# Reordering norm, routing and shared products ahead of the expert loop of a hybrid decoder layer

## The edit

VectorE normalizes the eighth tile before it chooses for the fifth, where it chose first; the placing of tiles 4 and 5 moves behind that norm too. ScalarE takes the eighth tile's square root ahead of copying the seventh tile's transposes. TensorE transposes the eighth tile ahead of the first shared product, and routers and counts stand between pieces of two, six or eight of the shared products' eight steps. The first sum of the shared expert on VectorE moves behind the table's arithmetic. On SyncE two loads of down weights (1 MB each) move from between the stores of the shared rows to behind the first two gathers.

```diff
 SyncE
             for t in range(NU):
-                if t == 2:
-                    sp.wait_ge(s_gu_done, NU)
-                    load_down(2, 2)
-                    load_down(3, 3)
...
             for k in range(2):
                 sp.wait_ge(gathered[k], 16)
+            load_down(2, 2)
+            load_down(3, 3)
             load_up(2, 2)
 TensorE
-            def shared_up(t, part=None):
+            def shared_up(t, ks=range(KD)):
...
-            counts(NT - 4)
+            turn_x1(NT - 1)
             pe.wait_ge(e_in, EARLY_LOADS)
             pe.wait_ge(s_gu_in, 32)
             pe.wait_ge(pre_read, NT - 1)
-            shared_up(0)
+            shared_up(0, range(0, 2))
+            counts(NT - 4)
+            shared_up(0, range(2, KD))
             router(NT - 2)
-            turn_x1(NT - 1)
-            shared_up(1, 0)
             counts(NT - 3)
             router(NT - 1)
-            shared_up(1, 1)
+            shared_up(1, range(0, 6))
             counts(NT - 2)
-            shared_up(2, 0)
+            shared_up(1, range(6, KD))
             shared_turn(0)
-            shared_up(2, 1)
+            shared_up(2, range(0, 6))
+            counts(NT - 1)
+            shared_up(2, range(6, KD))
             shared_down(0)
-            counts(NT - 1)
             shared_turn(1)
 ScalarE
-                if t:
+                if 0 < t < NT - 1:
                     x1_turned(t - 1)
...
+            x1_turned(NT - 2)
             scored_rows(NT - 3)
+            x1_turned(NT - 1)
             scored_rows(NT - 2)
-            x1_turned(NT - 1)
             scored_rows(NT - 1)
 VectorE
-                if t >= 3:
+                if 3 <= t < NT - 1:
                     put(t - 3)
-                if t >= 2:
+                if 2 <= t < NT - 2:
                     chosen(t - 2)
...
+            chosen(NT - 4)
+            put(NT - 4)
+            chosen(NT - 3)
+            put(NT - 3)
             chosen(NT - 2)
-            put(NT - 3)
             shared_hidden(0)
+            put(NT - 2)
             chosen(NT - 1)
-            put(NT - 2)
             shared_hidden(1)
             put(NT - 1)
             shared_hidden(2)
-            shared_sum(0)
...
             dve.scalar_tensor_tensor(ek[:, 1:2], ...).then_inc(ek_done, 1)
+            shared_sum(0)
             dve.wait_ge(tab_done, 1)
```

More of the change, by code:

```diff
@@ L1729, in rows_out @@
                 ins.then_inc(mix_done, 1)
-            def shared_up(t, part=None):
+            def shared_up(t, ks=range(KD)):
                 s = t % 2
-                if t >= 2 and part != 1:
+                if t >= 2 and 0 in ks:
                     pe.wait_ge(s_silu, t - 1)
-                for k in range(KD) if part is None else range(4 * part, 4 * part + 4):
+                for k in ks:
                     ins = pe.matmul(bank[s][:, :], turned_x1(t)[:, k, :], (s_gu if t <= NU else tail_gu)[:, k, :], start=k == 0,
                                     stop=k == KD - 1)
-                if part != 0:
+                if KD - 1 in ks:
                     ins.then_inc(s_gu_done, 1)
```

## The program it belongs to

```python
mix = token_mixer(...)                       # ends with merged @ w_out
x = layer_norm(ALPHA * x + mix, g1, b1)      # 1024 tokens x 1024

scores = sigmoid(x @ router_w.T)             # 64 experts
biased = scores + router_b
grp = top_k(biased.reshape(n, 8, 8), 2)[0].sum(-1)
emask = experts of the 4 best groups
eidx = top_k(where(emask, biased, NEG_INF), 6)
gate = scores[eidx] / sum * 2.5
# tokens are sorted by expert, each expert's list padded to blocks of 128
for each block (tokens tok, expert e):
    y = (silu(x[tok] @ wg[e]) * (x[tok] @ wu[e])) @ wd[e]
    routed[tok] += gate * y
shared = (silu(x @ sh_wg) * (x @ sh_wu)) @ sh_wd
x = layer_norm(ALPHA * x + routed + shared, g2, b2)
```

## The kernel as it stood

| | |
|---|---|
| time, median of 3 runs | 2014.35 us (2011.2 to 2014.96) |
| profiled execution | 2022.36 us, span 2020.5 us |
| TensorE matmul busy | 1961.8 us (97%) |
| VectorE busy | 1348.7 us (67%) |
| ScalarE busy | 928.7 us (46%) |
| GpSimd busy | 630.5 us (31%) |
| chain that ended last | PE 30%, DMA 14%, DVE 2%, issue 2% |

### Its profile

The page is one execution under the profiler, slowest core; times in us unless marked ns, Lnnn a source line. Parts: engine busy times, 40 slices in busy tenths (PEclk is TensorE's granted clock), DMA queues, the critical chain, the costliest instruction groups (busy, mean ns, idle before and its releaser), DMA issues. The chain is left out here.

```text
span 2020.5 us, 32323 instructions
## 1 busy us (share of the span) xinstructions
PE 1961.8 (97%) x9421; PEld 1478.5 (73%) x9422; DVE 1348.7 (67%) x2554; ACT 928.7 (46%) x1614; POOL 630.5 (31%) x406
## 2 busy tenths in 40 slices
PE   8999999999999999999999989999999999999996
PEld 7887787877768766668878647777777777677772
DVE  2794643444206777779877748787777887788767
ACT  2111221234212244441034247777777777677763
POOL 2443232323322220002142633333333333243334
PEclk9999999999999999999999999999999999999998
DMA  6122312122532210047770577999999999999976
GB/s 204 42 72 87 104 42 63 43 86 63 132 86 83 79 58 27 22 147 247 247 283 32 199 266 238 310 377 344 333 349 314 358 330 328 325 322 333 337 210 212
DMA packets 170898, 390.66 MB, mean 193 GB/s; under 512 B 27936, under 2 KB 100929, under 8 KB 146112
## 3 DMA queue, kind: packets, MB, share of 16 engines
q1 hardware_dynamic: 132464, 304.28, 41.7%
q0 software_dynamic: 29136, 68.52, 13.6%
q10 hardware_dynamic: 9216, 16.78, 2.2%
HBM read 338.58 MB, written 81.84 MB: 208 GB/s over the span
## 5 line engine op out<-in xcount | busy, mean ns | idle before, releaser
L649 PE MATMUL a_bank<-x_hi,w_hi 128*128 128x512 f32 x928 | 373.2, 402 | 0.0
L649 PE MATMUL a_bank<-x_hi,w_lo 128*128 128x512 f32 x928 | 362.6, 391 | 0.0
L649 PE MATMUL a_bank<-x_lo,w_hi 128*128 128x512 f32 x928 | 361.7, 390 | 0.0
L2352 DVE TENSOR_TENSOR u_lo<-w_gu,u_hi 128x1024 fp32r<-128x1024 f32 x225 | 268.1, 1219 | 37.3 <-ACT u_hi L1993 29.2
L584 POOL CAST w_hi<-w_raw 128x1024 fp32r<-128x1024 f32 x56 | 65.5, 1170 | 560.0 <-PE a_bank L649 560.0
L1993 ACT ACTIVATE u_hi<-w_gu 128x1024 fp32r x225 | 230.6, 1065 | 19.6 <-SPq L1487 19.0
L2367 DVE TENSOR_TENSOR d_lo<-w_d,d_hi 128x1024 fp32r<-128x1024 f32 x150 | 177.1, 1222 | 82.7 <-ACT d_hi L2101 81.4
L1783 PE MATMUL e_bank<-u_hi,x_g_hi 128*128 128x512 f32 x450 | 207.6, 461 | 0.0
L649 PEld LDWEIGHTS a_bank<-x_hi,w_hi 128*128 128x128 f32 x928 | 174.5, 188 | 40.8 <-issue 6.1
L649 PEld LDWEIGHTS a_bank<-x_hi,w_lo 128*128 128x128 f32 x928 | 174.3, 188 | 37.8
L649 PEld LDWEIGHTS a_bank<-x_lo,w_hi 128*128 128x128 f32 x928 | 174.7, 188 | 33.9 <-issue 0.5
(11 more groups left out here) (396 smaller groups left out, 3691.4 us busy)
## 6 DMA issues: line engine op xcount, KB each, us to landing
w_gu<-in_moe_wg SPq DMA_DIRECT2D x64, 1024.0 KB
w_gu<-in_moe_wu SPq DMA_DIRECT2D x64, 1024.0 KB
w_d<-in_moe_wd SPq DMA_DIRECT2D x64, 1024.0 KB
w_raw<-in_w_in SPq DMA_DIRECT2D x53, 512.0 KB, 3.8
gates<-gate_out ACTq DMA_DIRECT2D x64, 256.0 KB, 2.0
g_sb<-gates SPq DMA_DIRECT2D x16, 1024.0 KB, 5.3
acc_odd<-zero POOLq DMA_DIRECT2D x9, 512.0 KB, 15.0
work<-in_w_out SPq DMA_DIRECT2D x4, 1024.0 KB, 8.5
```

Source lines behind the costliest of these rows:

```text
L649: ins = pe.matmul(bank[h][:, :], w[:, c % 2, k, :], x[:, k, cols], start=(k == 0 and j == 0), stop=(k == KD - 1 and j == 2))
L2352: dve.tensor_tensor(up_part(u_lo[j]), up_weights(slot, j), up_part(u_hi[j]).bitcast(F32), ALU.subtract).then_inc(u_lo_dve, 1)
```

## Forecast, written ahead of the run

The prediction took TensorE to bound the kernel between the mixers' end and the expert loop. About -0.2 us from the gather and 0 to +1 us from the new order of products gave 2014.5 us, range 2007 to 2022.

## Timing with the edit

New time over old: 1.0019, so close to no change.

The changed kernel takes 2019.47 us, the median of 14 executions (2014.7 to 2020.68), where the kernel before took 2014.38 us (14 executions, 2011.06 to 2018.21). The ratio is 1.0019, 95% interval 1.0011 to 1.0027: slower by a small and certain amount.

The account below looks back on a forecast made before the run.

Parts of the forecast that it names:

- sum of -0.2 to +0.8 us: For the whole kernel: about -0.2 us from the gather plus 0 to +1 us from the new order of products.
- likeliest case: For the whole kernel: no change worth naming, 2014.5 us; a time within 0.2% was given a chance of 0.38.
- TensorE bounds this stretch: Between the mixers' end and the expert loop TensorE works almost without a gap, waiting only 0.22 us for gathered rows.
- The eighth norm starts about 3 us sooner: Ahead of the fifth choice, the eighth norm was to start about 3 us sooner, helping the scatter end sooner.
- The new order of products costs 0 to 1 us: On TensorE, the same products remain from about 1136 on; their new order was to add 0 to +1 us.
- The table's products: The table's matmuls on TensorE, at 1179.92 in the profile before, were to move by less than 1 us.
- The slower way: ScalarE's 8 us delay stays, holding the eighth transposes and first shared product until about 1142.5; end near 2021 us; slower: 0.31.
- The scatter ends some 5 us sooner: Fifth tile's scatter start from 1146.91 to 1145, last piece's end from 1181.34 to 1176, on a path with 0.22 us to give.
- The gather gets shorter: Without two down-weight loads in its stretch, the gather was to take 5 to 7 us, not 10.07; worth about -0.2 us.

## Review

### Why the prediction was wrong about the cost and right about the loads

The main cause of the slower time is the eighth norm placed ahead of the fifth tile's choice, with TensorE's list turned to match. From the start of the sixth tile's router to the first gathered block the changed kernel takes 66.62 us and, profiled again, 66.64 us; with only the two loads moved and the old order it takes 62.28 us. That is 4.3 us, and the medians are 5.1 us apart in the first comparison and 4.1 us in the second. In the changed kernel TensorE waits 3.17 us for that norm, with nothing else to do, and works at the lower clock behind the wait. With the old place of norm, choice and transposes, but the moved loads and counts between smaller pieces of the second and third products kept, the kernel took 2013.54 us beside 2014.55 us before, and the stretch 62.16 us. The order on VectorE and the order on TensorE were put back together, so the cause is shown for the two as one.

The prediction forecast no change worth naming, 2014.5 us, from a sum of -0.2 to +0.8 us. Its range of 2007 to 2022 us holds the measured 2019.47 us, by its width and not by its sum, which was 3 to 5 us short. The ratio of 1.0019 (1.0011 to 1.0027) lies at the edge of its likeliest case, within 0.2%, and the medians are 0.25% apart; that it came so near is luck. Point by point:

- **TensorE bounds this stretch.** Right. In the old order it works there with 3.15 us of gaps in 62.3 us, so whatever it waits longer goes to the end. Of the 4.3 us, gaps are 2.1 us (5.27 us against 3.15 us) and longer busy time is 2.3 us (61.43 us against 59.15 us), by the windows of the two traces, whose ends are rounded. Of the longer busy time 1.45 us lie in the first two steps of the first product, at the lower clock; what the rest goes to was not taken apart.
- **The eighth norm starts about 3 us sooner.** Wrong, and the ground of the step that failed, which is the next one. The norm needs TensorE's last product by `w_out`, which ends 0.2 us behind the start of the sixth router. With the choice taken out of its way VectorE idled 2.10 us for that product and then started the norm 0.20 us behind the router's start; in the old order, with the choice running in just that gap, it started 1.31 us behind it. The norm gained 1.1 us, and the fifth choice, which had been hidden, moved behind it.
- **The new order of products costs 0 to 1 us.** This is the step that failed: it is 4.3 us. The prediction held that TensorE would have the same products to do from the same time on, and had no term for a wait of TensorE for the norm itself, now ahead of the first product. The table's products, which it let move by less than 1 us, came 49.63 us behind the router's start in place of 45.30 us. While the norm runs for 5.7 us, TensorE has a router and eight transposes to do, 2.6 us, and then waits 3.17 us; in the old order a count and a whole first product of 7.11 us stood there, and TensorE only waited 1.05 us for the shared weights. The sum took the start of the first product, 1135.80, from a profiled execution of 2022.36 us, in which TensorE had gaps of 3.9 us ahead of that product (0.49, 2.12 and 1.28 us). With so late a start the wait for the norm seemed to cost nothing. In the trace with the loads alone the product starts 4.22 us behind the router's start, not 7.52 us as in that execution, and the changed kernel's starts 6.87 us behind it.
- **The slower way.** It named the right place, the eighth tile's transposes ahead of the first product, and a time of 2021 us, but the wrong reason. It feared that ScalarE would resume 8 us late again; no later trace has that delay. The norm alone was late enough: the first product starts 2.65 us later than in the old order (6.87 us against 4.22 us behind the router's start), not the 6.7 us of that way, so 2021 us came near 2019.47 us by luck.
- **The wait moves when TensorE's list alone is changed.** With the transposes and the fifth counts moved behind the whole first product, and VectorE as changed, TensorE waited 4.97 us for the sixth choice instead, and the kernel took 2024.07 us. The four last choices and placings alternate with TensorE's counts, so a late count makes the next choice late. Whether another order on TensorE hides the norm with VectorE's new order was not tried.
- **The clock.** Behind the wait of 3.17 us the granted clock shows 3.4 us at the lower of its two levels, 1.2 GHz, and the first two steps of the first product take 3.33 us. With three products that nothing uses in the wait they took 1.88 us, and the stretch 0.94 us less; the gain is too small for the kernel's time to show (2018.97 us). The Trainium skill says on its page "TensorE: Matmul & The Clock Gate", Part 1, that the clock is halved by a gate which follows how busy TensorE has been; all three profiled executions with this wait agree, each with 3.4 us at the lower level from about its end on.
- **The scatter ends some 5 us sooner, on a path with little to give.** Too large, and harmless. Counted from the router's start it ended at 45.66 us, where the old order with the loads moved has 46.67 us; the fifth tile's scatter began later, at 14.97 us against 10.94 us. The first gather was issued later, not sooner, 54.94 us against 53.03 us: VectorE copied the gather's addresses only behind its work on the table, which it gets from TensorE 4.3 us later, where in the old order it had waited 2.46 us for the slots.
- **The gather gets shorter and that is worth about 0.2 us.** Right in kind; 0.2 us is too little to be seen in these times. In the new order the gathers issued between 1175 and 1200 us took a median of 10.3 us to land with the loads in their old place and 6.8 us with them moved, inside the 5 to 7 us forecast. With the loads alone moved the kernel's time did not move (ratio 0.9998, 0.9988 to 1.0008), since TensorE was still at its shared products when the block came.

What stays open is whether the moved loads help the new order: the new order without them was at 1.0034 (1.0021 to 1.0048), the whole change at 1.0019 and 1.0021, and the intervals overlap.

### What to carry to other kernels

When work is moved ahead on one engine, count from the event that releases it: here the norm could not start before TensorE's last product, so taking 3.5 us of work out of its way gained 1.1 us and left the hidden work to be paid later. Ask what the bounding engine does while the moved work runs, and keep that time filled with products that depend on nothing new; the first shared product had covered the norm. And hold the profiled execution's own time against the median before its gaps are taken for the kernel's: of the 8 us that it had too many here, 7.3 us lay in the very stretch that the change acts in.

### What the runs showed of the hardware

A wait of 3.17 us, behind 2.6 us of router products and transposes, was followed by a lower granted clock of TensorE in all three profiled executions that had it, each time for 3.4 us; the window from 1131 to 1135 of the changed kernel has 0.57 (columns: stretch, us, busy time and count of each engine, granted clock, DMA share, GB/s):

```profile
1131.00:1135.00 4.00, 4.00 (x12) 2.03 (x11) 2.01 (x13) 1.08 (x2) 0.98 (x1) 0.57 1.01 414
```

With a wait of 1.05 us, and with 0.60 us behind filled time, it stayed at 1.00, as the window from 1129 to 1137 of the kernel with the three unused products in the wait shows:

```profile
1129.00:1137.00 8.00, 6.93 (x26) 3.43 (x25) 6.49 (x30) 3.85 (x7) 4.55 (x4) 1.00 1.03 399
```

A wait of 4.97 us, from about 1142.5 to 1147.5 in the kernel with the transposes behind the product, was followed by 10.2 us at the lower level, from 1145.8 on, though TensorE was busy again for most of them:

```profile
1145.00:1157.00 12.00, 9.48 (x28) 6.55 (x29) 8.32 (x46) 2.16 (x4) 9.12 (x10) 0.57 0.35 139
```

Shorter gaps in a row were followed by it as well: in the execution of 2022.36 us of the kernel before, gaps of 0.49, 2.12 and 1.28 us stand ahead of the first shared product, the clock is 0.51 from 1134.8 to 1141.6, and the product takes 10.05 us in place of 7.11 us.

The same kernel also meets the lower clock in different places from one execution to the next: 10.2 us of it ahead of the stretch in one profiled execution of the changed kernel and none in the other, which accounts for most of the 5.3 us between them (an estimate: at half the clock, 10.2 us lose about 5.1 us).

And one execution can hold delays that no other shows: in that of 2022.36 us ScalarE resumed 8.4 us behind the transposes that it needed, and SyncE issued the shared weights 3.8 us behind their release. The cause of these delays stays open.
